# Routing ranks taken straight from the matmul bank, and a rebuilt last layer norm

**Profile.** The page is one execution under the profiler, slowest core; times in us unless marked ns, Lnnn a source line. Parts: engine busy times, 40 slices in busy tenths (PEclk is TensorE's granted clock), DMA queues, the critical chain, the costliest instruction groups (busy, mean ns, idle before and its releaser), DMA issues.

```text
span 1584.1 us, 18480 instructions
## 1 busy us (share of the span) xinstructions
PE 1534.6 (97%) x7638; PEld 898.2 (57%) x7638; DVE 702.2 (44%) x1011; ACT 437.0 (28%) x580; POOL 9.5 (1%) x19
## 2 busy tenths in 40 slices
PE   9999999999999999899889999999999999999995
PEld 7888888885343343343348888888434335344332
DVE  5544577635333332233257574463544233233326
ACT  5334466424120111011035443352311012111101
POOL 0010000000000000000000000000000000000000
PEclk9999999999999999999999999999999999999998
DMA  8665233579999999999997555457999999999996
GB/s 338 246 198 211 107 133 143 214 296 370 415 427 425 429 427 427 428 428 426 424 414 289 197 201 186 154 201 282 388 407 427 425 428 422 420 429 427 428 421 260
DMA packets 53191, 527.48 MB, mean 333 GB/s; under 512 B 5835, under 2 KB 5899, under 8 KB 12786
## 3 DMA queue, kind: packets, MB, share of 16 engines
q1 hardware_dynamic: 51890, 522.27, 80.7%
q0 software_dynamic: 1216, 4.02, 0.8%
HBM read 524.17 MB, written 2.10 MB: 332 GB/s over the span
## 4 chain that ended last, share of the span: by engine, by line
PE 84%; DMA 11%; DVE 3%; ACT 1%; issue 0%; SPq 0%; DVEq 0%; ACTq 0%
PE bank L1454 34%; PE bank L930 11%; PE bank L932 11%; PE bank L931 11%; DMA w_all<-in_moe_w_down 8%; PE bank L1524 3%; PE bank L1410 3%; DMA w_all<-in_moe_w_gate_up 2%; DMA w_land<-in_od_w_in 1%; PE bank L1507 1%; PE bank L1614 1%; PE bank L1423 1%; PE bank L1539 1%; PE bank L942 1%; PE bank L1175 1%; DVE xg L2786 1%
## 5 line engine op out<-in xcount | busy, mean ns | idle before, releaser
L1454 PE MATMUL bank<-w_all,xg 128*64 128x512 f32 x1840 | 421.8, 598 | 12.2 <-DMA w_all<-in_moe_w_gate_up 10.5
L930 PE MATMUL bank<-w_hi,T_hi 128*128 128x512 f32 x736 | 290.5, 395 | 0.9 <-DVE w_lo L2346 0.7
L932 PE MATMUL bank<-w_hi,T_lo 128*128 128x512 f32 x736 | 287.0, 390 | 0.0
L931 PE MATMUL bank<-w_lo,T_hi 128*128 128x512 f32 x736 | 286.8, 390 | 0.0
L1454 PEld LDWEIGHTS bank<-w_all,xg 128*64 128x64 f32 x1840 | 130.3, 137 | 264.2 <-issue 239.7
L2267 DVE TENSOR_TENSOR w_lo<-w_land,w_hi 128x2048 fp32r<-128x2048 f32 x88 | 200.5, 2291 | 175.9 <-ACT w_hi L1819 175.8
L1819 ACT CAST w_hi<-w_land 128x2048 fp32r<-128x2048 f32 x92 | 174.7, 1914 | 220.5 <-PE bank L932 219.3
L2839 DVE TENSOR_TENSOR y_lo<-bank,y_hi 128x512 fp32r<-128x512 f32 x54 | 37.4, 692 | 408.8 <-ACT y_hi L2074 408.8
L2850 DVE SCALAR_TENSOR_TENSOR X<-bank,weight,X 128x512 f32<-128x512 f32 x224 | 152.5, 744 | 49.7 <-PE bank L1524 49.7
L930 PEld LDWEIGHTS bank<-w_hi,T_hi 128*128 128x128 f32 x736 | 138.2, 188 | 32.9 <-issue 2.8
L932 PEld LDWEIGHTS bank<-w_hi,T_lo 128*128 128x128 f32 x736 | 138.2, 188 | 28.8
(11 more groups left out here) (379 smaller groups left out, 1433.9 us busy)
## 6 DMA issues: line engine op xcount, KB each, us to landing
w_all<-in_moe_w_gate_up SPq DMA_DIRECT2D x106, 2048.0 KB, 17.8
w_all<-in_moe_w_down SPq DMA_DIRECT2D x48, 2048.0 KB, 20.0
w_land<-in_od_w_in SPq DMA_DIRECT2D x32, 1024.0 KB, 4.8
w_land<-in_ev_w_in SPq DMA_DIRECT2D x31, 1024.0 KB, 5.0
w_all<-in_moe_w_gate_up SPq DMA_DIRECT2D x18, 1024.0 KB, 10.3
w_land<-in_ev_w_out SPq DMA_DIRECT2D x16, 1024.0 KB, 4.9
w_all<-in_moe_w_down SPq DMA_DIRECT2D x16, 1024.0 KB, 24.4
w_land<-in_od_w_out SPq DMA_DIRECT2D x16, 1024.0 KB, 4.7
```

What stands on the lines that cost most here:

```text
L930: pe.matmul(dst, hi_l, hi_r, start=start, stop=False)
L931: pe.matmul(dst, hi_l, lo_r, start=False, stop=False)
L932: return pe.matmul(dst, lo_l, hi_r, start=False, stop=stop)
L1454: ins = pe.matmul(dst[halves[h], :], cols(c), U.weights(q, pos + h)[:, c, :], start=start and c == 0, stop=stop and c == 3)
```

**Starting point.**

| what | value |
|---|---|
| median of three runs | 1588.05 us |
| the profiled execution's own time, and its span | 1585.87 us, 1584.1 us |
| PE, DVE, ACT, POOL busy | 1534.6, 702.2, 437.0, 9.5 us |
| 2 MB expert gate/up transfers: count, median issue to landing | 106, 17.8 us |
| 1420 to 1430 us: DMA busy share, rate | 1.00, 426 GB/s |
| 1550 to 1560 us: DMA busy share, rate | 1.02, 409 GB/s |
| 1560 to 1570 us: DMA busy share, granted PE clock | 0.48, 0.98 |
| eight output stores of 256 KB: median issue to landing | 2.5 us |

**Computes.**

```python
x = layer_norm(ALPHA * x + mix, ln_mix_g[i], ln_mix_b[i])
ffn = grouped_moe(x, router_w, router_b, moe_w_gate[i], moe_w_up[i], moe_w_down[i])
x = layer_norm(ALPHA * x + ffn, ln_ffn_g[i], ln_ffn_b[i])

def layer_norm(x, g, b):
    mu = jnp.mean(xf, -1, keepdims=True)
    var = jnp.mean(jnp.square(xf - mu), -1, keepdims=True)
    return (xf - mu) * lax.rsqrt(var + EPS) * g + b

def grouped_moe(x, ...):
    scores = jax.nn.sigmoid(t @ router_w)
    biased = scores + router_b
    # best of 4 groups by the sum of its two best experts; the two best experts inside it
    for e in range(N_EXPERTS):
        h = silu(t @ w_gate[e]) * (t @ w_up[e])
        y = y + combine[:, e:e + 1] * (h @ w_down[e])
```

**Modification.** In routing, the diagonal of the triangular matrix becomes -4096, so that a token that chose an expert finds its rank minus 4096 in the bank, and one that didn't finds a number that no slot matches. VectorE adds 4096 and compares with the slot numbers in one instruction, from the bank, and writes the rank itself afterwards; `sel` takes one instruction instead of two.

In the last norm, (x - mean) * rstd * g + b becomes (x * g) * rstd + (shift * g + b) with shift = -mean * rstd. GpSimd makes x * g for the first three column blocks, VectorE for the fourth; TensorE turns shift and a column of ones into two rows for each token tile and multiplies them with the rows g and b, which fills a bank for each of the eight tiles; one VectorE pass finishes a tile. The single rows of g and b are loaded ahead of the weights of the last four experts, behind a wait of SyncE on `used`; b is no longer spread over 128 partitions. TensorE runs six extra matmuls after the last scatter.

```diff
-    put("lower", i[:, None] < i[None, :])
+    put("lower", (i[:, None] < i[None, :]) - FAR * np.eye(P))
...
+        x_gained = sb("x_gained", [P, TT, D], offset=2 * 6 * 16 * NB)
+        norm_rows = sb("norm_rows", [34, D], offset=b_at)
+        norm_cols = sb("norm_cols", [P, 34], offset=b_at + 4 * D)
+        norm_left = sb("norm_left", [34, P], offset=b_at + 4 * D + 192)
...
                 def body(q, first, last):                       # SyncE
+                    if layer and last:
+                        sp.wait_ge(used, U.used(q, 0) - 8)
+                        for a in range(TT):
+                            for i, v in enumerate((A["ln_ffn_g"], A["ln_ffn_b"])):
+                                sp.dma_start(norm_rows[32 * a + i:32 * a + i + 1, :], v[layer:layer + 1]) \
+                                    .then_inc(ffn_rows_in, 16)
...
-                for i, v in enumerate((A["ln_ffn_g"], A["ln_ffn_b"])):
+                for i, v in enumerate((A["ln_ffn_g"], A["ln_ffn_b"])[:1 if layer else 2]):
                     sp.dma_start(rows[:, :, i, :], v[layer:layer + 1].rearrange("o (n c) -> (o n) c", n=NBLK)
                                  .partition_broadcast(P)).then_inc(ffn_rows_in, 16)
-                if layer == 0:
-                    stream(SB_IN1, w_in1, NBLK, js=[0, 1])
+                    if layer == 0:
+                        stream(SB_IN1, w_in1, NBLK, js=[i])
...
+            pool.wait_ge(used, 4 * SB_MOE1 + 12 * NEXP - 8)     # GpSimd
+            pool.memset(norm_cols[:, :], 1.0).then_inc(gained_early, 1)
+            pool.wait_ge(ffn_rows_in, 112)
+            for n in range(NBLK - 1):
+                for a in range(TT):
+                    pool.wait_ge(acc_done, 8 * (4 * (2 * NQUAD - 1) + 2) + added(n, a))
+                    pool.tensor_tensor(x_gained[:, a, n * NB:(n + 1) * NB], X[:, a, n * NB:(n + 1) * NB],
+                                       rows[:, n, 0, :], ALU.mult).then_inc(gained_early, 1)
...
-                keep_warm_part(NB // 2)                         # TensorE, end of route_tokens
+                keep_warm_part(NB // 4)
...
+                        pe.wait_ge(rank_ready, layer + 1)       # first_two
...
                 experts(layer)                                  # TensorE, moe
+                if layer:
+                    keep_warm(6)
...
+                if layer:
+                    pe.wait_ge(ln_shift, 3)
+                    pe.transpose(bank[0][0:34, 0:P], norm_cols[:, :], ident).then_inc(shifts_turned, 1)
+                    pe.wait_ge(ffn_rows_in, 112)
+                    pe.wait_ge(shifts_out, 1)
+                    for k in range(TT * NBLK):
+                        n, a = k // TT, k % TT
+                        for h in range(2):
+                            ins = pe.matmul(bank[(k + 1) % 8][halves[h], :], norm_left[32 * a:32 * a + 2, halves[h]],
+                                            norm_rows[32 * a:32 * a + 2, n * NB:(n + 1) * NB], start=True, stop=True)
+                        ins.then_inc(offset_filled, 1)
...
                     root(4)                                     # ScalarE
+                    act.wait_ge(shifts_turned, 1)
+                    act.copy(norm_left[:, :], bank[0][0:34, 0:P]).then_inc(shifts_out, 1)
...
-                step(dve.tensor_scalar(order, group_order, 0.0, None, ALU.is_equal))
-                dve.tensor_tensor(sel.rearrange("p a (g e) -> p (a g) e", e=EPG), first_two,
-                                  order.unsqueeze(2).to_broadcast([P, TT * NGRP, EPG]), ALU.mult).then_inc(sel_ready, 1)
+                dve.scalar_tensor_tensor(sel.rearrange("p a (g e) -> p (a g) e", e=EPG),
+                                         group_order.unsqueeze(2).to_broadcast([P, TT * NGRP, EPG]), 0.0, first_two,
+                                         ALU.is_equal, ALU.mult).then_inc(sel_ready, 1)
 
                 low(layer, 0)
-                dve.wait_ge(sel_ready, layer + 1)
-                step(dve.tensor_scalar(r13, sel, -FAR, FAR, ALU.mult, ALU.add))
                 dve.wait_ge(rank_done, layer + 1)
                 got = bank[0][:, 64:128].rearrange("p (a e) -> p a e", a=TT)[:, :, 0:NEXP]
-                dve.tensor_tensor(rank[:, :, 0:NEXP], got, r13, ALU.add).then_inc(rank_ready, 1)
-                dve.wait_ge(rank_ready, layer + 1)
-
-                one_hot(rank[:, :, 0:4], ks=(0,), half=True)
+                for a, done in enumerate((place_half, place_r_ready)):
+                    dve.scalar_tensor_tensor(place_r[:, a, :, 0, :], got[:, a, 0:4].unsqueeze(2).to_broadcast([P, 4, CAP]),
+                                             FAR, cst("iota0")[:, 0:CAP].unsqueeze(1).to_broadcast([P, 4, CAP]),
+                                             ALU.add, ALU.is_equal).then_inc(done, 1)
+                dve.tensor_scalar(rank[:, :, 0:NEXP], got, FAR, None, ALU.add).then_inc(rank_ready, 1)
...
+            def times_gain(n, a):
+
+                return dve.tensor_tensor(x_gained[:, a, n * NB:(n + 1) * NB], X[:, a, n * NB:(n + 1) * NB], rows[:, n, 0, :],
+                                         ALU.mult)
+
+            def last_norm():
+
+                moments(4)
+                dve.wait_ge(ffn_rows_in, 112)
+                chain(times_gain(NBLK - 1, 0))
+                dve.wait_ge(gained_early, 1)
+                dve.wait_ge(ln_root, 5)
+                dve.scalar_tensor_tensor(norm_cols[:, 0:33:32], meanvar[:, :, 0], -1.0, rstd, ALU.mult, ALU.mult) \
+                    .then_inc(ln_shift, 1)
+                chain(times_gain(NBLK - 1, 1))
+                dve.wait_ge(gained_early, TT * (NBLK - 1) + 1)
+                for k in range(TT * NBLK):
+                    n, a = k // TT, k % TT
+                    if n == NBLK - 1 and a == 0:
+                        chain.wait()
+                    dve.wait_ge(offset_filled, k + 1)
+                    dve.scalar_tensor_tensor(X[:, a, n * NB:(n + 1) * NB], x_gained[:, a, n * NB:(n + 1) * NB],
+                                             rstd[:, a:a + 1], bank[(k + 1) % 8][:], ALU.mult, ALU.add).then_inc(x_ready, 1)
...
-                layer_norm((1, 4)[layer], X, x_ready, after)
+                if layer:
+                    last_norm()
+                else:
+                    layer_norm(1, X, x_ready, after)
```

More of the change, by code:

```diff
@@ L556, in build @@
         pair_placed, ffn_rows_in = sem("pair_placed"), sem("ffn_rows_in")
+        gained_early, shifts_turned, shifts_out, offset_filled = (sem(n) for n in (
+            "gained_early", "shifts_turned", "shifts_out", "offset_filled"))
         gate_half_in, block_half_in = sem("gate_half_in"), sem("block_half_in")
@@ L2640, in route_tokens @@
                 by_group = biased.rearrange("p a (g e) -> p (a g) e", e=EPG)
-                order, group_order = (route[:, k].rearrange("p a (g e) -> p (a g) e", e=EPG)[:, :, 0] for k in (8, 9))
+                group_order = route[:, 9].rearrange("p a (g e) -> p (a g) e", e=EPG)[:, :, 0]
                 inside = route[:, 6].rearrange("p a (g e) -> p (a g) e", e=EPG)
@@ L2710, in route_tokens @@
                 finished(layer, 1)
+                dve.wait_ge(rank_ready, layer + 1)
                 one_hot(rank[:, :, 0:4], ks=(1,))
@@ L2718, in route_tokens, with one_hot @@
                 tokens_out(Q, qs=(6,))
-            def one_hot(ranks, wide=False, ks=(0, 1), half=False):
+            def one_hot(ranks, wide=False, ks=(0, 1)):
                 for k in ks:
@@ L2732, in one_hot @@
                             ranks[:, a, n:4].unsqueeze(2).to_broadcast([P, 4 - n, CAP]), ALU.is_equal)
-                        if half and a == 0:
-                            ins.then_inc(place_half, 1)
                     ins.then_inc(done, 1)
@@ L2980, in moe @@
                     dve.wait_ge(over_dve[layer], steps)
+                    for n in range(NBLK - 1 if layer else 0):
+                        for a in range(TT):
+                            times_gain(n, a).then_inc(over_dve[layer], 1)
+                    if layer:
+                        steps += TT * (NBLK - 1)
                     for n in range(NBLK):
```

**After the run.** About level: a run takes 0.22% more time than it did.

| | median of 17 runs | range |
|---|---|---|
| kernel before | 1587.97 us | 1585.19 to 1589.99 us |
| changed kernel | 1591.34 us | 1590.27 to 1594.15 us |

The ratio is 1.0022 (95% interval 1.0016 to 1.0029): the change makes the kernel slower by 3.4 us, going by the medians.

The account below looks back on a forecast made before the run. It took VectorE to bound routing and the last norm, and the experts' weight stream on the DMA between them. Savings of 1.3 + 3.0 - 0.3 - 0.5 = 3.5 us gave 1584.5 us, 8 times in 10 between 1580 and 1589.

Parts of the forecast that it names:

- The charge for the wait: Ahead of the last four experts' weights: SyncE's new wait, with the four row loads, costs 0.5 us.
- The hold: SyncE at the last four experts: five more units freed than their first transfer needed, so held about 10 us.
- The cover: DMA queue during SyncE's wait: at 17.8 us from issue to landing, some 13 us of queued transfers cover it, barely.
- The strongest way to the other side: SyncE's wait empties the DMA for 4 us and GpSimd's multiplies finish 3 us late: 1590.5 us.
- Routing: VectorE's chain in both layers: three instructions fewer, about 0.21 us each, saving 0.6 us a layer, 1.3 us in both.
- The last norm: From reciprocal to last VectorE pass at the end: 7.6 us instead of 10.6, 3.0 less before the stores' part.
- The start of the passes: Last norm, after the reciprocal: multiply 0.7, shift 0.2, then transpose, ScalarE's copy and first matmuls 1.3 us together.
- The stores: At the end: eight stores come 0.66 us apart and may queue a little, giving back some 0.3 us.
- GpSimd: done before the passes: Last norm: GpSimd's six multiplies should be done by the passes, most running while the last columns are made.

**Why the prediction was wrong.**

The prediction was 1584.5 us (1580 to 1589); the kernel took 1591.34. The main cause is the wait that SyncE was given ahead of the weights of the last four experts: it let the weight stream run dry. With the single-row loads moved behind all weights and the wait gone, the otherwise unchanged new kernel took 1583.15 us; with the wait put back and the loads left late, 1589.32; and the old kernel with nothing but this wait added took 1595.04, where the old kernel itself took 1585.88 in the same series (ratio 1.0048, interval 1.0030 to 1.0066). By the two traces routing gained 1.3 us, the two layers' one-hot rows came another 2.0 us earlier, probably by the swapped order of two loads, the wait cost 8.0 and the norm gained 0.0, which makes the 4.7 us; the forecast was 1.3 + 3.0 - 0.3 - 0.5 = 3.5 us saved.

**The charge for the wait: mis-sized, 0.5 us forecast, about 8 us measured.** The prediction held SyncE for about 10 us and covered that with 13 us of queued transfers. Both figures were off.
- The hold: with the wait, the first of the four gate/up transfers behind it was issued at 1433.63 us. With the loads moved behind all weights and no wait, where the transfers before these were issued 0.3 us earlier, it was issued at 1416.82. That is 16.5 us. The prediction counted five more units (weight blocks of 1 MB that TensorE has used up) than this first transfer needs, and took that for about 10 of the 13.2 us in which the four transfers are issued. But TensorE's program counts these units off in pairs, so five are six, which is just what the fourth of these transfers waits for. Without the wait that fourth one was issued at 1429.65 us, and with it SyncE was released at 1429.79: the wait alone takes the whole rhythm of the four, about 12.7 us. Then SyncE still had to issue four loads and read the expert numbers, which took until 1433.63; in the program without the wait the numbers are read before SyncE waits for a free place.
- The cover: 17.8 us from issue to landing include the transfer's own time, and the 13 us were an estimate that no row shows. The DMA share was 0.74 in the stretch from 1424 to 1428 us and 0.05 in the next, so the queue was empty at about 1427, 10 us after the next transfer would have been issued.
- The price: 7.2 us of transfer time were lost by the share. Counted in bytes (252 GB/s from 1424 to 1444 us, where the kernel without the wait and with the loads moved has 430) it is 8.3. The part from the second layer's first one-hot rows to the last addition of expert sums grew by 7.97 us. The DMA ran at a share of 1.01 and 429 GB/s in the 24 us before the gap and at 1.01 and 426 from 1440 to 1560, so nothing could be caught up. The Trainium skill (DMA: Bandwidth & Descriptors, section "Where 436 GB/s comes from") puts the ceiling of the 16 ports between the DMA engines and SBUF at 435 GB/s; the 426 of the trace lie just below it. The same section lets one core's share of the memory, about 358 GB/s, bind for transfers between memory and SBUF. The trace does not agree: with one core at work, the measured rate lies well above that.

**The strongest way to the other side** that the prediction named was this wait, with 4 us of an empty DMA, and GpSimd 3 us late, at 1590.5 us. The time came near that, but by luck and not by that sum: the DMA stood for 7.2 us, GpSimd cost the end nothing, and the new norm's gain, which that sum keeps, was missing.

**Routing: right.** Forecast were 0.6 us a layer for three short instructions less. From the end of the last reduction to the first one-hot row, the first layer took 2.00 us before and 1.35 after, the second 1.99 and 1.34.

**The swapped loads between the layers: left out of the sum.** The change also lets the first new weight block of the next layer go ahead of the second spread row b. Between the two layers' first one-hot rows the kernel gained 2.59 us, and routing explains 0.65 of them. In the chain of waits of the kernel before, the next layer's first matmul waited for that weight:

```profile
805.62 15.55 DMA w_land<-in_od_w_in
821.18 0.14 issue
821.31 1.96 PE bank L976 x4
```

In the changed kernel the same matmul stands right behind the last scatter:

```profile
817.66 1.22 PE bank L1598 x8
818.88 3.43 PE bank L997 x8
```

That is read from the two traces; the swap was not run by itself. Routing and swap together, with the old norm and no wait, took 1584.71 us (ratio 0.9983).

**The last norm: 2.7 us forecast with the stores' part, 0.0 measured.** Two steps failed. Counted from the end of the last addition of expert sums to X, the forecast has the last pass at 9.8 us (the reciprocal at 2.15, as before, and 7.6 more); it ended at 11.5, 1.7 too late, and the stores took 1.0 more than they were charged with. That is the whole 2.7.
- The start of the passes: 2.2 us after the reciprocal were forecast, 3.2 measured, or 4.0 in the run with one multiply less on GpSimd, where the reciprocal came at its old time. The six extra matmuls that TensorE runs as filler were not priced. They stand as twelve records, 0.43 us apart, and keep TensorE until 4.24 us after the last addition, while the shift that its next step needs was ready at 3.6, or at 2.8 in the run with one multiply less on GpSimd. In both, the first pass began 6.1 us after the last addition. That fewer of them would start it earlier is argued from this; it was not tried.
- The stores: 0.3 us were charged, 1.3 measured. The passes did end earlier, 11.49 us after the last addition instead of 12.74. But the tiles now come 0.66 us apart, and the stores are slower than that: from 1580.9 to 1587.9 us the DMA was busy for a share of 1.00 at 289 GB/s, which is 0.91 us for a tile of 256 KB. The end came 4.4 us after the last pass instead of 3.1. With six of the eight stores left out it came 3.0 us after it. The 1.25 us that the passes gained went there in full.

**GpSimd: done before the passes, but it held VectorE up, which the prediction did not price; harmless here.** Its six multiplies ran from 1568.26 to 1575.68 us, late because row g, spread over the 128 partitions, landed late, and ended 3.4 us before the first pass. VectorE's tiny addition, begun at 1574.71, took 0.99 us instead of 0.17 and ended with them. With one multiply less on GpSimd it took 0.17 us again. The Trainium skill (SBUF — State Buffer, section "Who interferes with whom") says that a tensor_scalar can use the port pair that VectorE shares with GpSimd, and that whoever issues later is blocked until the other's instruction is through; the trace agrees. The 0.8 us did not reach the end, because TensorE's filler lasted longer.

**What to carry to other kernels.**

A wait put into the queue of an engine that issues a stream holds everything behind it. Price it by the time from when the stream's next issue would have come to the release, plus whatever the engine does between its release and that issue; read the release from the issue that waits for the same count, in the steps in which the count really moves. Then compare with the transfers still queued, not with the landing time of one. Small loads that are needed late can stand behind the stream: moved there, they left the end at 15.82 us, against 15.85 before. And a shorter compute chain at the end is worth only what the filler ahead of it and the stores behind it leave: look first at how fast the stores drain when the tiles come closer together.

**What the runs showed of the hardware that was not expected.**

- Stores of 256 KB tiles, in rows of 2 KB, drained at 289 GB/s over 7 us with the DMA share at 1.00, where the weights came in at 426 to 429 GB/s with the same share.
- A VectorE addition on two columns waited 0.8 us for a GpSimd multiply in progress; the statistics of two tiles of 512 columns (1.29 us before, 1.29 after) ran beside GpSimd at their old speed.
- GpSimd took 1.24 us for a 128x512 multiply (six in 7.42), VectorE 0.67.
